# Hybrid diffusion backbone on eight cores: nineteen modulation slabs summed over chunks on VectorE, and the first mixer in another order

**Profiler page.** One profiled execution on the slowest core, in us unless ns is written; L12 is line 12 of the kernel. 1 busy time (PEld: TensorE's weight loads), 2 busy tenths in 40 slices (PEclk: granted clock), 3 DMA queues, 4 the chain that ended last, 5 costly groups with the idle time before them and its releaser, 6 DMA issues.

```text
span 1371.8 us, 17819 instructions; the slowest of 8 cores (1363.8 to 1371.8 us)
## 1 busy us (share of the span) xinstructions
PE 1227.7 (89%) x6753; PEld 576.7 (42%) x6870; DVE 434.9 (32%) x653; ACT 421.6 (31%) x601; POOL 105.9 (8%) x162
## 2 busy tenths in 40 slices
PE   0697999998678678998899999999998999999999
PEld 0243444444233234443444444444444544444444
DVE  0231212247773573521112343211234244211111
ACT  2441111137565864611111233111134245111100
POOL 1200000012201010011000000100000000100000
PEclk9898999999898689999999999999998899999999
DMA  9899745415232456379984305997613504995011
GB/s 180 177 167 171 116 86 92 93 13 115 62 66 53 79 94 123 62 122 171 171 153 78 59 1 86 168 174 142 121 32 123 93 4 72 166 169 97 8 59 57
DMA packets 27939, 139.79 MB, mean 102 GB/s; under 512 B 5072, under 2 KB 5328, under 8 KB 15952
## 3 DMA queue, kind: packets, MB, share of 16 engines
q0 software_dynamic: 22096, 121.12, 51.9%
q1 hardware_dynamic: 5760, 17.52, 3.7%
HBM read 251.33 MB, written 8.40 MB: 189 GB/s over the span
## 4 chain that ended last, share of the span: by engine, by line
PE 78%; DMA 8%; DVE 5%; ACT 5%; issue 4%; POOL 1%; DVEq 0%; ACTq 0%; POOLq 0%; SPq 0%
PE pp L355 42%; PE pp L421 22%; DMA RING<-wada 7%; PE pp L443 4%; PE pp L686 2%; PE pp L365 2%; ACT SCR L748 2%; PE pp L504 1%; PE pp L579 1%; ACT H L748 1%; PE pp L564 1%; DVE WD L979 1%; PE pp L567 1%; ACT WD L748 1%; PE pp L376 1%
## 5 line engine op out<-in xcount | busy, mean ns | idle before, releaser
L355 PE MATMUL pp<-H,RING 128*128 128x512 bf16 x2879 | 645.4, 383 | 20.5 <-ACT H L748 15.5
L355 PEld LDWEIGHTS pp<-H,RING 128*128 128x128 bf16 x2944 | 288.7, 99 | 368.9 <-issue 32.9
L748 ACT ACTIVATE SCR<-pp 128x512 f32<-128x512 f32 (+2 forms) x230 | 154.3, 673 | 557.2 <-PE pp L355 495.4
L421 PE MATMUL pp<-HID,WD 128*128 128x512 bf16 x1377 | 303.9, 379 | 1.8
L979 DVE TENSOR_TENSOR HID<-SCR,pp 128x512 bf16<-128x512 f32 x176 | 121.0, 687 | 474.0 <-PE pp L355 466.2
L421 PEld LDWEIGHTS pp<-HID,WD 128*128 128x128 bf16 x1408 | 137.1, 98 | 164.3
L982 DVE SCALAR_TENSOR_TENSOR X<-pp,COEF,X 128x512 f32<-128x512 f32 x96 | 72.1, 751 | 252.1 <-PE pp L421 221.0
L748 ACT ACTIVATE SCR<-X 128x512 bf16<-128x512 f32 (+1 forms) x96 | 58.8, 626 | 223.4 <-DVE X L982 194.4
L365 PE MATMUL pp<-SC,RING 128*128 128x1 bf16 x1152 | 34.6, 164 | 65.4 <-DMA RING<-wada 53.4
L748 ACT ACTIVATE H<-SCR,MOD,COEF 128x512 bf16<-128x512 f32 x96 | 71.7, 804 | 7.3 <-DVE SCR L979 7.2
L979 DVE TENSOR_TENSOR SCR<-X,SCR 128x512 f32<-128x512 f32 x96 | 62.3, 686 | 29.8 <-ACT SCR L748 29.7
(11 more groups left out here) (87 smaller groups left out, 561.5 us busy)
## 6 DMA issues: line engine op xcount, KB each, us to landing
RING<-wgu POOLq DMA_DIRECT2D x44, 1024.0 KB, 16.6
RING<-wada POOLq DMA_DIRECT2D x36, 1024.0 KB, 12.2
WD<-wdn POOLq DMA_DIRECT2D x44, 512.0 KB, 24.2
RING<-win POOLq DMA_DIRECT2D x5, 1024.0 KB, 8.9
X<-xin SPq DMA_DIRECT2D x2, 2048.0 KB, 12.8
RING<-wout POOLq DMA_DIRECT2D x4, 1024.0 KB, 9.1
yout<-X SPq DMA_DIRECT2D x16, 256.0 KB, 2.0
RING<-btab POOLq DMA_DIRECT2D x4, 896.0 KB, 8.2
```

The costliest lines, as they stand in the source:

```text
L355: ins = e.matmul(out, wv[:, k, cols], H[:, k, tk(t)], start=k == 0, stop=k == 7)
L421: ins = e.matmul(PS[4 + g % 2], WD[:, f, d * 128:(d + 1) * 128], HID[:, f, tk(t)], start=f == 0, stop=f == NF - 1)
L748: return e.activation(out=out, in_=in_, func=func, **kw)
```

**Timings so far.**

| what | us |
|---|---|
| median of 3 runs | 1377.87 (1376.58 to 1380.94) |
| the profiled execution's own time | 1373.46 |
| its span, slowest core | 1371.8 (cores 1363.8 to 1371.8) |
| TensorE matmuls busy | 1227.7 (89%) |
| VectorE busy | 434.9 (32%) |
| ScalarE busy | 421.6 (31%) |
| GpSimd busy | 105.9 (8%) |
| modulation matmuls (N = 1) busy | 34.6, and 65.4 idle ahead of them |

**Reference program.**

```python
def trunk(x, cond, prm, past):
    s_cond = jax.nn.silu(cond)
    for l in range(DEPTH):
        mod = (s_cond @ prm['w_ada'][l] + prm['b_ada'][l]).reshape(-1, N_MOD, D_MODEL)
        g = prm['norm_g'][l]
        hh = modulate(rms_norm(x, g[0]), mod[:, 0], mod[:, 1])
        x = x + 0.5 * mod[:, 2][:, None, :] * swiglu(hh, prm['ffn1_gate'][l], prm['ffn1_up'][l], prm['ffn1_down'][l])
        hh = modulate(rms_norm(x, g[1]), mod[:, 3], mod[:, 4])
        # y: mix_ab (even l) or fourier_mix (odd l) of hh
        x = x + mod[:, 5][:, None, :] * y
        hh = modulate(rms_norm(x, g[2]), mod[:, 6], mod[:, 7])
        x = x + 0.5 * mod[:, 8][:, None, :] * swiglu(hh, prm['ffn2_gate'][l], prm['ffn2_up'][l], prm['ffn2_down'][l])

def mix_ab(h, ...):
    proj = h @ w_in
    q, k, v, xb, gb = jnp.split(proj, [...], axis=-1)
    q = rms_norm(q, q_g) * (HEAD_DIM ** -0.5)      # per head
    k = rms_norm(k, k_g)
    # attention of q, k, v and the cached context (o); beside it:
    xc = depthwise_conv_centred(xb, conv_w, conv_b)          # four taps
    r, i = sigmoid(block_diag_linear(xc, ...)), sigmoid(block_diag_linear(xc, ...))
    a = exp(LRU_C * r * log_sigmoid(lam));  u = sqrt(1 - a * a) * (i * xc)
    # h_f, h_b: scan h = a * h + u over the tokens, forward and backward
    y_b = (h_f + h_b) * gelu(gb)
    return concatenate([o, y_b]) @ w_out
```

**Change tried.** Nineteen of the 36 modulation slabs, all those of the gate and up stages and those of the down stages of the second and third feed-forward, are treated differently. VectorE forms, over the slab's 8 chunks, the sum of chunk times silu(cond) in f32 (one instruction of 128x512 a chunk, in two chunks a pair over four pairs, or three a down product), splits it into a bf16 part and a bf16 rest, and TensorE, six pairs or four down products after the start, sums both over the partitions against a column of ones: 8 matmuls of N = 1 instead of 32. The slot of such a slab is given up by VectorE's last chunk, not by TensorE's last matmul.

In the first mixer the fill pieces are of 4 matmuls instead of 6 and are spread over other items; the projections for the third convolution go from ahead of the attention into its fill, those for query and key 5 and 6 out of it, in between the gates; two modulation slabs go between the gates and after them and write other PSUM banks. The third and fourth convolution are copied out of PSUM by VectorE (one 128x1024 copy each) and made by GpSimd, as four scaled products, three sums and a copy of 128x1024 each, and small ones at the edges. VectorE's order follows.

```diff
@@ -41,11 +41,11 @@
 ADA_PRO = [(0, 2), (0, 3), (0, 0), (0, 1)]
 ADA_GU = {0: {14: (0, 4), 20: (0, 5)},
           1: {6: (0, 16), 10: (0, 17), 16: (1, 2), 22: (1, 3), 28: (1, 0), 34: (1, 1)},
-          2: {8: (1, 8), 16: (1, 9), 24: (1, 6), 32: (1, 7), 38: (1, 10)},
+          2: {8: (1, 8), 16: (1, 9), 24: (1, 6), 32: (1, 7), 36: (1, 10)},
           3: {8: (1, 16), 16: (1, 17)}}
 ADA_DN = {0: {0: (0, 8), 2: (0, 9), 4: (0, 6), 6: (0, 7)},
-          1: {2: (1, 4), 5: (1, 5)},
-          2: {2: (1, 11), 5: (1, 14)},
+          1: {0: (1, 4), 3: (1, 5)},
+          2: {0: (1, 11), 3: (1, 14)},
           3: {}}
 ADA_MIX = [(0, 10), (0, 11), (0, 14), (0, 15), (0, 12), (0, 13)]
 ADA_FOU = [(1, 15), (1, 12), (1, 13)]
...
@@ -82,19 +86,20 @@
 GATE_PP = [0, 2, 0, 1, 0, 1, 0, 1, 2, 0, 1, 0, 1, 0, 1, 0]
 GELU_N = (2, 4, 5, 6)
-CONV0, CONV1 = (0, 7, 14, 22), (7, 14, 22, 30)
+CONV0, CONV1 = (0, 7, 14, 25), (7, 14, 25, 36)
 QK_PP = (3, 0, 3, 3, 3, 3, 3, 3)
-FILL = {1: [("ss", 2)], 3: [("q", 3, 0, 6)], 4: [("q", 3, 6, 8), ("k", 3, 0, 4)], 5: [("k", 3, 4, 8)], 8: [("ss", 3)],
-        10: [("xb", 0)], 11: [("xb", 1)],
-        18: [("q", 4, 0, 6)], 19: [("q", 4, 6, 8), ("k", 4, 0, 4)], 20: [("k", 4, 4, 8)], 23: [("ss", 4)],
-        25: [("q", 5, 0, 6)], 26: [("q", 5, 6, 8), ("k", 5, 0, 4)], 27: [("k", 5, 4, 8)],
-        28: [("q", 6, 0, 6)], 29: [("q", 6, 6, 8), ("k", 6, 0, 4)], 30: [("k", 6, 4, 8)], 33: [("ss", 6)],
-        34: [("q", 7, 0, 6)], 35: [("q", 7, 6, 8), ("k", 7, 0, 4)], 36: [("k", 7, 4, 8)], 39: [("ss", 7)],
-        43: [("ada", 3)], 47: [("ada", 4)], 51: [("ada", 5)]}
-
-NORMS_AT = {2: 2, 9: 3, 24: 4, 34: 6, 40: 7}
+FILL = {0: [("ss", 2)], 2: [("q", 3, 0, 4)], 3: [("q", 3, 4, 8)], 4: [("k", 3, 0, 4)], 5: [("k", 3, 4, 8)], 8: [("ss", 3)],
+        10: [("xb", 2, 0, 0, 4)], 11: [("xb", 2, 0, 4, 8)], 12: [("xb", 2, 1, 0, 4)], 13: [("xb", 2, 1, 4, 8)],
+        16: [("xb", 3, 0, 0, 4)], 17: [("xb", 3, 0, 4, 8)], 18: [("xb", 3, 1, 0, 4)], 19: [("xb", 3, 1, 4, 8)],
+        21: [("q", 4, 0, 4)], 22: [("q", 4, 4, 8)], 23: [("k", 4, 0, 4)], 24: [("k", 4, 4, 8)], 27: [("ss", 4)],
+        29: [("ss", 6)], 31: [("q", 7, 0, 4)], 32: [("q", 7, 4, 8)], 33: [("k", 7, 0, 4)], 34: [("k", 7, 4, 8)],
+        37: [("ss", 7)], 43: [("ada", 3)], 46: [("ada", 4)], 49: [("ada", 5)]}
+
+ADA_PS = {(0, 11): 4, (0, 14): 5}
+
+NORMS_AT = {1: 2, 9: 3, 30: 6, 38: 7}
 def ffn_uses(fi):
...
@@ -334,6 +349,8 @@
         if use[0] == "f":
             return s_um, use[1] * NP + max(POS[use[1]][f, t] for f in (2 * use[2], 2 * use[2] + 1) for t in range(2)) + 1
+        if use[0] == "a" and use[1:] in ADAV:
+            return s_adv, 10 * ADAV.index(use[1:]) + 8
         if use[0] == "a":
             return s_adam, ADA_N[use[1:]] + 1
         if use[0] == "in":
@@ -362,8 +379,17 @@
             w = slab(("a", l, s))
             for cc in range(4):
                 for k in range(8):
-                    ins = e.matmul(PS[7][:, cc:cc + 1], w[:, k, cc * 128:(cc + 1) * 128], SC[:, k:k + 1],
+                    ins = e.matmul(PS[ADA_PS.get((l, s), 7)][:, cc:cc + 1], w[:, k, cc * 128:(cc + 1) * 128], SC[:, k:k + 1],
                                    start=k == 0, stop=k == 7)
+            ins.then_inc(s_adam, 1)
+
+        def ada_sum(l, s):
+
+            q.wait_ge(s_adv, 10 * ADAV.index((l, s)) + 10)
+            q.wait_ge(s_adad, ADA_N[l, s])
+            for cc in range(4):
+                e.matmul(PS[7][:, cc:cc + 1], ADH[:, cc * 128:(cc + 1) * 128], ONESB[:, 0:1], start=True, stop=False)
+                ins = e.matmul(PS[7][:, cc:cc + 1], ADL[:, cc * 128:(cc + 1) * 128], ONESB[:, 0:1], start=False, stop=True)
             ins.then_inc(s_adam, 1)
         def ss(b, c):
@@ -405,9 +431,9 @@
                         ss(b1, c)
                 if p == 0 and fi == 2:
                     ss_added(b1)
-                if p in ADA_GU[fi]:
+                if p - 6 in ADA_GU[fi]:
                     q.wait_ge(s_rs, 2 * b1 + 1)
-                    ada(*ADA_GU[fi][p])
+                    ada_sum(*ADA_GU[fi][p - 6])
             q.wait_ge(s_wd, 16 * NG * (fi + 1))
             nb = NORM[(0, 1) if fi == 0 else (1, 0) if fi == 1 else (1, 1)] if fi < 3 else None
             for t in range(2):
@@ -422,8 +448,10 @@
                                        start=f == 0, stop=f == NF - 1)
                     ins.then_inc(s_dn, 1)
                     if fi < 3:
-                        if t == 0 and d in ADA_DN[fi]:
+                        if t == 0 and fi == 0 and d in ADA_DN[fi]:
                             ada(*ADA_DN[fi][d])
+                        if t == 0 and fi > 0 and d - 4 in ADA_DN[fi]:
+                            ada_sum(*ADA_DN[fi][d - 4])
                         if d == 0 and t == 1:
                             ss_added(nb)
@@ -448,14 +476,18 @@
                     elif t == 1:
                         ss(nb, 6 + d)
-        def xb(j, t):
+        def xb(j, t, k0=0, k1=8):
             use = ("in", "S0" if j < 2 else "S1")
             filled(use)
             if j == 2:
-                q.wait_ge(s_sig, 8)
+                q.wait_ge(s_qrs, 7)
             if j == 3:
-                q.wait_ge(s_qrs, 7)
-            mm8(PS[(0, 2, 2, 6)[j] + t], slab(use), slice((j % 2) * 128, (j % 2) * 128 + 128), t, s_xbm)
+                q.wait_ge(s_xf, 1)
+            w, c0 = slab(use), (j % 2) * 128
+            for k in range(k0, k1):
+                ins = e.matmul(PS[(0, 2, 6, 6)[j] + t], w[:, k, c0:c0 + 128], H[:, k, tk(t)], start=k == 0, stop=k == 7)
+            if k1 == 8:
+                ins.then_inc(s_xbm, 1)
         def gb(j, t):
             i = j * 2 + t
@@ -493,11 +525,9 @@
                 elif u == 2:
                     q.wait_ge(s_qrs, 1)
                 elif u == 4:
-                    q.wait_ge(s_cv, CONV1[3])
-                elif u in (3, 5, 7):
+                    q.wait_ge(s_xf, 2)
+                elif u in (3, 5, 6, 7):
                     q.wait_ge(s_qrs, 2 * (u - 1) + 1)
-                elif u == 6:
-                    q.wait_ge(s_adad, ADA_N[ADA_MIX[2]] + 1)
             c0 = half * 256 + (j % 2) * 128
             w = slab(use)
             for k in range(k0, k1):
@@ -547,7 +577,6 @@
             q.wait_ge(s_ae, n - 1)
             if n < 2:
                 q.wait_ge(s_qrs, 3)
-                q.wait_ge(s_cv, CONV1[2])
             if n in (J_END[1], J_END[1] + 1):
                 q.wait_ge(s_sig, 16)
             q.wait_ge(s_qw, 4 * (j + 1))
@@ -573,6 +602,8 @@
             j, c = CALLS[ci]
             if first:
                 q.wait_ge(s_aob, ci - 1)
+            if n == J_END[1]:
+                q.wait_ge(s_adad, ADA_N[ADA_MIX[2]] + 1)
             q.wait_ge(s_ae, n + 1)
             for a, jt in enumerate(tiles):
                 for h in range(2):
...
@@ -638,8 +669,6 @@
             qk_ss(0)
             values(6)
             values(7)
-            xb(2, 0)
-            xb(2, 1)
             qk(1, 0)
             qk(1, 1)
             qk(2, 0)
@@ -655,12 +684,21 @@
                     gb(j, t)
             gates(8)
             gates(9)
+            gates(10)
+            qk(5, 0, 0, 4)
+            gates(11)
+            qk(5, 0, 4, 8)
+            gates(12)
+            qk(5, 1, 0, 4)
+            gates(13)
+            qk(5, 1, 4, 8)
+            gates(14)
+            ada(*ADA_MIX[1])
+            gates(15)
+            ada(*ADA_MIX[2])
             qk_ss(5)
-            for m in range(10, 16):
-                gates(m)
-            q.wait_ge(s_qrs, 11)
-            ada(*ADA_MIX[1])
-            ada(*ADA_MIX[2])
+            qk(6, 0)
+            qk(6, 1)
             attention(J_END[1], J_END[3])
             q.wait_ge(s_aob, 16)
             q.wait_ge(s_yb, 4)
...
@@ -958,6 +997,7 @@
         act(SM[:, 16:24], par("lam", 0, 8), AF.Exp, scale=-1.0).then_inc(s_asu, 1)
         q.wait_ge(s_dsu, 7)
         act(SM[:, 32:40], SM[:, 24:32], AF.Ln).then_inc(s_asu, 1)
+        act(SCF[:], par("cond", 0, 8), AF.Silu).then_inc(s_asu, 1)
         act(SC[:], par("cond", 0, 8), AF.Silu).then_inc(s_asu, 1)
         for c in range(8):
             square(0, c, s_x[0], 16)
...
@@ -1024,6 +1064,30 @@
                 q.wait_ge(s_adad, n + 1)
                 ts(COEF[:, l, sub, 1, :], MOD[:, l, 3 * sub + 2, :], (1.0 if sub == 1 else 0.5), None,
                    ALU.mult, None).then_inc(s_coef, 1)
+
+        def ada_add(l, s, k0, k1):
+
+            v = 10 * ADAV.index((l, s))
+            use = ("a", l, s)
+            if k0 == 0:
+                q.wait_ge(s_ring[SLOT[use]], FULL[use])
+                q.wait_ge(s_asu, 3)
+            for k in range(k0, k1):
+                q.wait_ge(s_adv, v + k)
+                w = slab(use)[:, k, :]
+                if k == 0:
+                    ts(ADV, w, SCF[:, 0:1], None, ALU.mult, None).then_inc(s_adv, 1)
+                else:
+                    stt(ADV, w, SCF[:, k:k + 1], ADV, ALU.mult, ALU.add).then_inc(s_adv, 1)
+
+        def ada_parts(l, s):
```

(168 more changed lines are left out.)

**Predicted.** TensorE was taken to bound the kernel in the feed-forward stages. Slabs 13, load stall 4 and first mixer 15 us sum to 32 us, so 1377.9 - 32 = 1346 us, range 1330 to 1364.

**Effect.** Faster: a run takes 0.76% less time than it did.

The changed kernel takes 1367.82 us (median of 6 runs, 1367.12 to 1370.61), beside 1379.67 us for the kernel before on the same chips. The ratio is 0.9924, with a 95% interval of 0.9912 to 0.9937: 10.5 us faster (8.7 to 12.1), where 32 were forecast.

A forecast was written before the change was run, and what follows sets the result against it.

The forecast's parts named there:

- 15 us from the new order of the first mixer: First mixer: attention starting sooner, projections filling waits between gates, and a little less waiting inside the fill give 15 us.
- the way to the other side: GpSimd's convolutions, some 20 us each, hold up squares and loads; with starved second feed-forward, 35 us back, 1384 us; slower 0.03.
- The slabs' 13 us: Feed-forward stages: eight matmuls take a quarter of 0.94 us, so nineteen slabs give 19 x 0.7 = 13 us.
- The stall's 4 us: One slab stalls TensorE 9.21 us until its load lands; VectorE waits instead, next feed-forward slab comes behind, so 4 us.
- The attention's start: First mixer: 9.17 us idle until a key cast behind VectorE's third convolution; moving that and four products saves most of 9.
- The waits around the two modulation slabs behind the gates: First mixer: 8.04 us wait for ScalarE's chain ahead of these slabs; projections between the gates should fill some 5 us.
- a little: First mixer: a little less waiting inside the fill, with no size of its own, counted within the mixer's 15 us.

**Why the prediction was wrong.**

The forecast was 1346 us, 32 us faster; the kernel took 1367.8, 10.5 us faster. Three terms made the sum: 13 us from nineteen modulation slabs that TensorE multiplies in 8 instead of 32 matmuls, 4 us from a stall for one slab's load that VectorE would now sit out, and 15 us from the new order of the first mixer.

**The main cause: GpSimd's convolutions stood in one queue with work that TensorE waits for.** This is the step that failed. The mixer was to give 15 us; alone, put into the kernel before, its new order made the kernel 4.4 us slower (ratio 1.0032, interval 1.0021 to 1.0044). In the changed trace GpSimd spends 406.1 to 428.3 us on the third convolution and 428.9 to 448.0 on the fourth. Its squares for the next query and key tile have their input by 426.4 and start at 447.9, and TensorE is idle for 22.2 us. With these two convolutions made by VectorE, and all else of the new order kept, the kernel was 20 us faster than the change and 30 us faster than before (ratio 0.9779), and the mixer 14.3 us shorter than before, near the 15 that the forecast had for it. So the rest of the new order is worth about what was forecast as a total, though not by the parts that were forecast (below); the convolutions on GpSimd took it back and 4 to 5 us more.

The prediction had the price right: some 20 us each at 2.4 us an operation, and it named squares and loads held up behind them. But it used them only for the way to the other side, with 3% for slower, and its sum held none of it: this term was put at nothing. (Its slower case does not add up either: 35 us given back to 1346 make 1381 us, and 1384 was written.) GpSimd has about 41 us of convolutions between 406 and 448 us, and the squares, wanted 20 us into that, are behind the end of it. One glance at the program's order (third convolution, load, fourth, squares, two loads) beside 2 x 20 us would have given a stall of about 20 us.

The Trainium skill, in "GPSIMD Engine Reference", section 4.1 Engine selection, says to put elementwise work on VectorE and calls GpSimd about twice as slow with two inputs. The trace agrees in direction: the squares of 128x1024 took 1.89 us on GpSimd at best, where VectorE's two-input operations of that size take 1.22, a factor of 1.55, and sums of two f32 inputs 1.99 to 2.35, a factor of 1.6 to 1.9. The whole convolution has a worse factor, 19.1 to 22.2 us against 6.2, because GpSimd's form has a product and a sum for each tap (2.8 and 2.0 to 2.4 us) where VectorE's has one fused operation of 1.28.

**The cure was not one swap.** With the squares moved ahead of the fourth convolution, the 22.2 us wait fell to 3.6, and the kernel gained 6.4 us and not the 15 expected: the gates then waited 4.2 us for the fourth convolution, and a modulation slab was awaited for 10.2 us, since GpSimd issues its load too, behind the same convolution. 3.6 + 4.2 + 10.2 = 18 of the 22 us were still there. With the convolutions on VectorE that load was issued at 435.4 us instead of 447.2, and TensorE did not wait for it. What moving the load as well would give, with the convolutions left on GpSimd, was not tried.

**The slabs' 13 us: right in size.** Alone they made the kernel 14.0 us faster (11.7 to 16.2), with a loss of about 2 us in the first feed-forward inside; the seventeen behind the mixer gave some 16. A slab now takes TensorE 0.20 us (eight matmuls from 147.32 to 147.52) instead of 0.94, a little less than the quarter that was taken. In the third feed-forward's gate and up stage, five slabs gave 156.9 - 153.3 = 3.6 us, 0.72 each; in the second, six gave 7.0, where 4.3 would be the slabs' own. The rest goes with a higher clock, 0.95 granted before and 0.99 after on core 0 from 560 to 735 us; with the mixer's order alone it was 0.96, with the slabs alone 0.99. The sum had no term for it, and how much of the rest the clock makes was not measured. Waits for loads did not go there (9.0 us for modulation slabs before, 9.1 for feed-forward slabs after); they changed their name. VectorE had the room: 133 operations of 749 ns, and no gate or up product waits for its hidden activations in the changed trace.

**The stall's 4 us: wrong in sign.** The start of the kernel, up to the first down product, got 2.9 us longer. The 9 us stop for a modulation slab went away as forecast, and a stop of 9.6 to 13.6 us for the feed-forward slab loaded behind it came. That slab's landing is the limit, whichever engine takes the one ahead. TensorE no longer has a pair and 32 small matmuls to make in between, and after the one long stop the next 80 matmuls take 18.8 to 20.3 us instead of 17.4: on core 7 TensorE stood still until 128.3 us, was granted 0.61 until 133 and 1.00 behind that. With only these two slabs given back to TensorE, it was granted 0.60 from 118 to 124 us, but what it made in that time came ahead of the next slab's landing anyway. That kernel's stage ended at 221.2 us instead of 224.6, and it was 3.2 us faster than the change, uncertain by some 3. Over all seven profiles the stage ends at 222.8 to 224.6 us with these slabs on VectorE and at 220.7 to 221.8 with them on TensorE, so the loss is 1 to 4 us.

**The attention's start: mis-sized.** Most of 9.2 us of idle ahead of it was to go. The stretch up to it got 2.9 us shorter, though 16 matmuls for the third convolution, some 3.5 us, had left it: the idle stayed, at 9.6 us. The key cast that ends it no longer waits behind VectorE's convolution, but for ScalarE. In the changed trace ScalarE still has an exponential at 356.3 us that waits for VectorE's product, then a table load, then the reciprocal root for tile 1 until 361.5, and the cast follows at 364.8. ScalarE, VectorE and TensorE there, on core 7:

```profile
356.32 1.15 ACT L786 ACTIVATE HID<-HID,SM 128x1024 f32<-128x1024 f32 x1 [1.75 <-DVE HID L1019]
...
360.45 1.06 ACT L786 ACTIVATE SCR<-SCR 128x1024 f32<-128x1024 f32 x1
```
```profile
364.77 0.43 DVE L1272 CAST HID<-SCR 128x512 bf16<-128x512 f32 x1
```
```profile
365.45 1.01 PE L593 MATMUL pp<-RING,SB 128*128 128x256 bf16 x4 [9.64 <-DVE HID L1272]
```

The waits were read as VectorE's because it was the last of them; ScalarE's chain was right beneath. In the kernel before (core 4) the same root was ready at 357.9 us,

```profile
356.80 1.06 ACT L748 ACTIVATE SCR<-SCR 128x1024 f32<-128x1024 f32 x1
```

and the products that use it began at 361.15, behind the convolution. So the convolution by itself held the attention up by 3.3 us at most, an estimate from these two rows, and not by most of 9. That ScalarE's chain is what holds the rest is read from the trace and was not tried by itself.

**The waits around the two modulation slabs behind the gates: right.** Some 5 us were to come back there. Before, TensorE waited 8.0 us ahead of the first and 3.0 ahead of the second; in the changed kernel it waits 1.2 us ahead of the second and 4.5 for ScalarE behind them (core 7), so some 5 us are gone. With the convolutions on VectorE, TensorE's idle time in the mixer is 44 to 47 us on cores 0 to 3, where it was 55 to 58 before: nothing came off ahead of the attention, 5 to 6 us between the first gate and the second half, and some 5 in the two halves of the attention, where the forecast had only "a little".

**What to carry to other kernels.**

Before work goes to an engine that "is idle", list what stands behind it in that engine's program, in time order: small operations and load issues that others wait for inherit its whole length. Where an engine issues the loads, a long elementwise job on it delays transfers too, and the bill comes some 20 us later under the name of a DMA. A wait for one load in a queue is not removed by moving its reader to another engine when the next load is needed soon behind it: ask what that one waits for, and whether the idle time is merely gathered into one longer stop, with the matmuls that follow it at the lower clock behind the last landing instead of ahead of it.

**What the runs showed of the hardware.**

GpSimd's products over 4 x 255 or 4 x 254 elements took 2.82 to 2.84 us each time, while its one product over 1024 contiguous elements took 1.19 us in the fourth convolution. In the third the contiguous one took 3.06 us; VectorE ran its scan from 405.75 to 408.10 us beside it. Likewise a square of GpSimd took 3.86 us at 385.96, with a scan of VectorE from 385.78, against 1.89 at its best, and small copies of VectorE took 0.93 to 1.61 us instead of 0.17 beside such work. The Trainium skill, in "GPSIMD Engine Reference", section 1 Specifications, says that GpSimd's interfaces to SBUF are shared with VectorE and contend when VectorE reads two inputs from SBUF; these rows agree, and so does a product of VectorE that took 2.04 us at 361.96 instead of 0.74, beside a square of GpSimd from 361.57. Not every pair shows it: GpSimd's product at 409.27 took its 2.84 us with a scan of VectorE beside it from 409.92. No run separated it.

TensorE's granted clock, as a share of the upper of its two levels (2.4 and 1.2 GHz), was lower where it stood still and just behind, as the mean of stretches at either: on core 7 of the changed kernel it was 1.00 from 87 to 114 us, 0.63 from 115 to 128 with TensorE idle, 0.61 from 128.3 to 133 with TensorE busy again, and 1.00 behind that. In the stretch from 362 to 445 us on core 0, which holds most of the 22.2 us stall, it was 0.89 before and 0.79 in the changed kernel.
